# A fused decoder layer on one core: late cache copies, router logits and small reads each issued in another place

## The diff under test

The copies that GpSimd issued in the output projection are cut into ten parts, which SP issues in the NSA stage behind the tables of the pairs 2 to 11, with a semaphore of their own. The router's nine loads move to SP's queue in the output projection, behind its small reads and ahead of half 4 of w_o. TensorE makes the logits there too: the sample rows' and tile 0's between the products of block 2, tile 1's in block 3, those of the tiles 2 and 3 behind their transposes, all in bank 7. The router begins with DVE's adds. The 21 small reads of the last norm move from ACT's queue to GpSimd's.

```diff
                     eng.dma_start(tab[p % 2][:, h, :], W["tab_view"](2 * p + h)).then_inc(s[f"t_in{p % 2}"], 16)
+                copy_late(R, eng, p)
             eng.wait_ge(s["psA"], evA(SLOTS))
             eng.wait_ge(s["psB"], SLOTS)
             for n in range(4):
...
+def copy_late(R, eng, part):
+
+    I, O = R.i, R.o
+    last = DB - 1
     f4 = "r k h d -> r (k h d)"
+    if part == 2:
+        eng.dma_start(O[2][0, 0].rearrange(f4), R.proj[0:SEQ, C_KV:C_KV + 1024]).then_inc(R.copied_late, 16)
+    if part == 3:
+        eng.dma_start(O[4][0, 0].rearrange(f4), R.proj[0:SEQ, C_KV + 1024:C_KV + 1536]).then_inc(R.copied_late, 16)
+        eng.dma_start(O[3][0].rearrange("b r k h d -> (b r) (k h d)"), R.proj[SEQ:TOK, C_KV:C_KV + 1024]).then_inc(R.copied_late, 16)
+        for b in range(DB):
...
+    if 4 <= part < 7:
+        g = part - 4
+        win = DIL[g][0]
         keep = min(win, SEQ)
         for kv, c0 in enumerate((C_DK, C_DV)):
-            copy(O[6 + 2 * g][0, 0, :, kv].rearrange("r h d -> r (h d)"), R.proj[SEQ - keep:SEQ, c0 + g * 512:c0 + g * 512 + 512])
+            eng.dma_start(O[6 + 2 * g][0, 0, :, kv].rearrange("r h d -> r (h d)"),
+                          R.proj[SEQ - keep:SEQ, c0 + g * 512:c0 + g * 512 + 512]).then_inc(R.copied_late, 16)
...
+    if part == 7:
+        eng.dma_start(flat_rows(O[5], last, 0, 508, 16), flat_rows(I["cache_nsa_win"], last, 4, 512, 16)).then_inc(R.copied_late, 16)
+        eng.dma_start(flat_rows(O[7], last, 0, 124, 16), flat_rows(I["cache_dil0"], last, 4, 128, 16)).then_inc(R.copied_late, 16)
+    if part == 8:
+        eng.dma_start(flat_rows(O[9], last, 0, 508, 32), flat_rows(I["cache_dil1"], last, 4, 512, 32)).then_inc(R.copied_late, 16)
+    if part >= 9:
+        r0, r1 = 512 * (part - 9), min(512 * (part - 8), 2044)
+        if part == 11:
+            r1 = 2044
+        eng.dma_start(flat_rows(O[11], last, r0, r1, 32 if r1 < 2044 else 60), flat_rows(I["cache_dil2"], last, r0 + 4, r1 + 4, 32 if r1 < 2044 else 60)).then_inc(R.copied_late, 16)
+
+LATE = 1 + 2 + DB + 3 * 2 * (DB + 1) + 2 + 1 + 3
...
-            eng.wait_ge(R.copied, 16 * R.copies)
+            eng.wait_ge(R.copied, 16 * 4 * (DB - 1))
+            eng.wait_ge(R.copied_late, 16 * LATE)
 
...
+            eng.dma_start(W["wr"][:, :, 0:4], I["w_router_group"][0].rearrange("(k p) c -> p k c", p=P)).then_inc(R.router_in, 16)
+            eng.dma_start(W["wr"][:, :, 4:20], I["w_router_expert"][0].rearrange("(k p) c -> p k c", p=P)).then_inc(R.router_in, 16)
...
+            eng.dma_start(W["pair_no"][:, :], I["pair_no"]).then_inc(R.router_in, 16)
+            eng.dma_start(W["steps"][:, :], I["steps"]).then_inc(R.router_in, 16)
             for n in range(4, 16):
...
+
+            def logits(t, ready, count):
+                t0, n = TT[t]
+                if t == 0:
+                    pe.wait_ge(R.router_in, 144)
+                pe.wait_ge(s[ready], count)
+                for k in range(KT):
+                    last = pe.matmul(R.banks[7][0:n, 20 * t:20 * t + 20], R.xt[:, k, t0:t0 + n], W["wr"][:, k, :], start=(k == 0), stop=(k == KT - 1),
+                                     skip_group_check=True)
+                return last
...
+                    logits(0, "hT_done", 4)
+                if nb == 3 and t == 2:
+                    logits(1, "hT_done", 8)
             turn(2)
+            logits(2, "hT_done", 12)
             turn(3)
+            logits(3, "hT_done", 16)
 
         @block.vector
...
-            act.activation(R.xt[:, :, SEQ:TOK], R.banks[7][:, :].rearrange("p (k t) -> p k t", t=NS), ACT.Copy)
+            act.activation(R.xt[:, :, SEQ:TOK], R.banks[7][:, :].rearrange("p (k t) -> p k t", t=NS), ACT.Copy).then_inc(s["sT_done"], 1)
...
-
-        @block.gpsimd
-        def _(eng):
-            begin(eng)
...
-        def _(act):
-            act.dma_start(avg[:, :], I["avg"]).then_inc(s["fold_in"], 16)
+        @block.gpsimd
+        def _(eng):
+            eng.dma_start(avg[:, :], I["avg"]).then_inc(s["fold_in"], 16)
...
                 q = slice(32 * j, 32 * j + 32)
                 for i in range(2):
...
+                    eng.dma_start(fold[f"f{i}"][q, :, :], folded(R.pairs[i * TOK + SEQ:i * TOK + TOK, :], j)).then_inc(s["fold_in"], 16)
...
-
+                    eng.dma_start(fold[n][q, :, :], I[src][0, 1:2, :].rearrange("t (n j c) -> j t n c", j=4, c=P)[j].to_broadcast([NS, NB, P])).then_inc(s["fold_in"], 16)
+
+        @block.scalar
+        def _(act):
             def weigh(t):
...
-
-        @block.sync
-        def _(eng):
-            eng.dma_start(wr[:, :, 0:4], I["w_router_group"][0].rearrange("(k p) c -> p k c", p=P)).then_inc(s["in"], 16)
...
-            eng.dma_start(steps[:, :], I["steps"]).then_inc(s["in"], 16)
...
-            pe.wait_ge(s["in"], 144)
-            for t, (t0, n) in enumerate(TT):
-                for k in range(KT):
-                    last = pe.matmul(R.banks[t][0:n, 0:20], R.xt[:, k, t0:t0 + n], wr[:, k, :], start=(k == 0), stop=(k == KT - 1))
-                last.then_inc(s["ps"], 1)
...
             dve.drain()
             for t, (t0, n) in enumerate(TT):
-                dve.wait_ge(s["ps"], t + 1)
-                dve.tensor_tensor(lg[0:n, t, :], R.banks[t][0:n, 0:20], br[0:n, :], ALU.add)
+                dve.tensor_tensor(lg[0:n, t, :], R.banks[7][0:n, 20 * t:20 * t + 20], br[0:n, :], ALU.add)
...
-        phase_wo_norm(R, w_o, wo_at, load_gu, late_copies)
         with ExitStack() as c:
             W = {"gw": R.sb("gw", [P, 2, NTT], ctx=c), "own": R.sb("own", [P, 2, NGT], U32, ctx=c), "whose": R.sb("whose", [P, NX], I32, ctx=c)}
+            W.update({n: R.sb("rt_" + n, shape, ctx=c) for n, shape in (("wr", [P, KT, 20]), ("br", [P, 20]), ("first", [P, 16]), ("before", [P, P]),
+                                                                          ("real", [P, NTT]), ("pair_no", [P, 2 * NTT]), ("steps", [P, P + 2 * NE]))})
+            phase_wo_norm(R, W, w_o, wo_at, load_gu)
             phase_router(R, W)
             phase_experts(R, W, w_gu, w_dn, gu_at)
             phase_last_norm(R, W["gw"], outs)
```

More of the change, by code:

```diff
@@ L978, in copy_old_rows @@
     for g, (win, a) in enumerate(((128, 16), (512, 32), (2048, 128))):
[L979 to L988, removed]
-    f4 = "r k h d -> r (k h d)"
[L991 to L997, removed]
+        eng.dma_start(flat_rows(O[7 + 2 * g], b, 0, win - 4, a), flat_rows(I[f"cache_dil{g}"], b, 4, win, a)).then_inc(R.copied, 16)
@@ L2035, in folded, with phase_wo_norm @@
     return rows.rearrange("t (n j c) -> j t n c", j=4, c=P)[j]
-def phase_wo_norm(R, w_o, first, next_loads, begin):
+def phase_wo_norm(R, W, w_o, first, next_loads):
     nc, I = R.nc, R.i
@@ L2152, in _ @@
                     last.then_inc(s["sT_ps"], 1)
+                if nb == 2 and t == 2:
+                    logits(4, "sT_done", 1)
+                if nb == 2 and t == 3:
+                    logits(0, "hT_done", 4)
+                if nb == 3 and t == 2:
+                    logits(1, "hT_done", 8)
             turn(2)
+            logits(2, "hT_done", 12)
             turn(3)
+            logits(3, "hT_done", 16)
         @block.vector
@@ L2392, in _ @@
             eng.wait_ge(s["out"], 16 * 12)
-        @block.scalar
-        def _(act):
-            act.dma_start(avg[:, :], I["avg"]).then_inc(s["fold_in"], 16)
+        @block.gpsimd
+        def _(eng):
+            eng.dma_start(avg[:, :], I["avg"]).then_inc(s["fold_in"], 16)
             for j in range(4):
@@ L2511, in phase_router @@
     with ExitStack() as ctx:
-        wr = R.sb("wr", [P, KT, 20], ctx=ctx)
         lg = R.sb("lg", [P, NTT, 20], ctx=ctx)
-        br = R.sb("br", [P, 20], ctx=ctx)
-        first = R.sb("first_w", [P, 16], ctx=ctx)
-        before = R.sb("before_sb", [P, P], ctx=ctx)
+        br, first, before, real, pair_no, steps = (W[n] for n in ("br", "first", "before", "real", "pair_no", "steps"))
         ones = R.sb("ones_sb", [P, P], ctx=ctx)
-        real = R.sb("real_sb", [P, NTT], ctx=ctx)
-        pair_no = R.sb("pair_no_sb", [P, NP], ctx=ctx)
-        steps = R.sb("steps_sb", [P, P + 2 * NE], ctx=ctx)
         m1, m2, m3, pg = (R.sb(f"rt_m{i}", [P, NTT], ctx=ctx) for i in range(4))
@@ L2537, in phase_router @@
         own2 = R.sb("rt_own2", [P, NGT], ctx=ctx)
-        s = {n: R.sem("rt_" + n, ctx) for n in ("in", "ones", "ps", "to_exp", "exp", "picked", "counts", "placed", "table", "out")}
+        s = {n: R.sem("rt_" + n, ctx) for n in ("ones", "to_exp", "exp", "picked", "counts", "placed", "table", "out")}
         block = ctx.enter_context(nc.Block())
-        @block.sync
-        def _(eng):
-            eng.dma_start(wr[:, :, 0:4], I["w_router_group"][0].rearrange("(k p) c -> p k c", p=P)).then_inc(s["in"], 16)
-            eng.dma_start(wr[:, :, 4:20], I["w_router_expert"][0].rearrange("(k p) c -> p k c", p=P)).then_inc(s["in"], 16)
-            eng.dma_start(br[:, 0:4], I["b_router_group"].to_broadcast([P, 4])).then_inc(s["in"], 16)
```

(6 more changed lines are left out.)

30 lines of the change are left out of this document (16 added, 14 removed).

## The computation

```python
h = x * (1 + sc1) + sh1
mix, state = mixer(h @ w_in)              # NSA heads and dilated heads
a = mix @ w_o                             # output projection
x = layer_norm(ALPHA * x + (1 + g1) * a, ln_g[0], ln_b[0])
h = x * (1 + sc2) + sh2
lg = h @ w_rg + b_rg                      # 4 groups: router
le = h @ w_re + b_re                      # 16 experts, best 2 of the best group
x = layer_norm(ALPHA * x + (1 + g2) * hier_moe(h), ln_g[1], ln_b[1])
```

## The kernel as it stood

| | us |
|---|---|
| median of 3 runs | 3262.72 |
| lowest and highest run | 3252.4, 3265.66 |
| profiled execution | 3269.97 |
| its span, first to last instruction | 3268.6 |
| TensorE busy | 2623.1 (80%) |
| DVE, ACT, POOL busy | 651.6, 506.9, 466.6 |
| mean granted TensorE clock | 0.888 |

### Its profile

How to read it: one execution, slowest core, us unless ns; L and a number is a source line. 1 busy time by engine, 2 the same in 40 slices (tenths; PEclk the granted TensorE clock), 3 DMA queues, 4 the chain that set the end, 5 groups by cost and what they waited for, 6 DMA issues and landing times. The chain is left out here.

```text
span 3268.6 us, 39097 instructions
## 1 busy us (share of the span) xinstructions
PE 2623.1 (80%) x15984; PEld 1370.9 (42%) x15984; DVE 651.6 (20%) x1761; ACT 506.9 (16%) x1222; POOL 466.6 (14%) x718
## 2 busy tenths in 40 slices
PE   5599999999999647666596739986897599999950
PEld 2244444444444415544463525543444344444420
DVE  0100000000000002221231447751233211111107
ACT  1000000000000002322221426640000011111101
POOL 1000100100010131323100115543000000000000
PEclk8799999999999858878787869998897699999985
DMA  7764956847757353445296332139554389987733
GB/s 317 265 239 179 343 187 226 307 183 264 273 204 261 100 221 127 170 180 206 64 357 221 73 128 64 59 115 358 202 193 158 122 310 337 373 302 270 269 140 111
DMA packets 224561, 693.11 MB, mean 212 GB/s; under 512 B 28672, under 2 KB 45920, under 8 KB 197019
## 3 DMA queue, kind: packets, MB, share of 16 engines
q1 hardware_dynamic: 175972, 458.31, 39.1%
q0 software_dynamic: 42368, 220.94, 18.5%
q10 hardware_dynamic: 6048, 11.34, 1.0%
HBM read 664.01 MB, written 166.88 MB: 254 GB/s over the span
## 5 line engine op out<-in xcount | busy, mean ns | idle before, releaser
L425 PE MATMUL bank<-ring,xt 128*128 128x512 f32 (+1 forms) x2048 | 852.5, 577 | 19.6 <-PEq L435 11.6
L425 PEld LDWEIGHTS bank<-ring,xt 128*128 128x128 f32 x2048 | 378.9, 191 | 484.3 <-issue 472.2
L2794 PE MATMUL bank<-ring,hsT 128*128 128x512 f32 x768 | 339.1, 595 | 0.8 <-DVE hsT L2853 0.8
L2104 PE MATMUL bank<-ring,xt 128*128 128x512 f32 x512 | 226.7, 604 | 47.6 <-DMA ring<-in_w_o 47.6
L2794 PEld LDWEIGHTS bank<-ring,hsT 128*128 128x128 f32 x768 | 144.7, 191 | 174.4 <-issue 173.2
L459 DVE TENSOR_TENSOR mod<-bank,mod 128x512 f32 x4 | 2.8, 692 | 970.9 <-PE bank L214 970.9
L451 ACT ACTIVATE proj_stage<-bank 128x512 f32<-128x512 f32 (+2 forms) x80 | 41.1, 514 | 962.1 <-PE bank L425 941.9
L2813 PE MATMUL bank<-wd,hidT 128*128 128x512 f32 x384 | 171.2, 599 | 11.3 <-ACT hidT L2840 11.3
L2104 PEld LDWEIGHTS bank<-ring,xt 128*128 128x128 f32 x512 | 98.5, 194 | 171.0 <-issue 171.0
L471 POOL DMA_DIRECT2D proj<-proj_stage x64 | 35.1, 549 | 825.1 <-ACT proj_stage L451 825.1
L214 PE MATMUL bank<-ring,ct 128*32 128x512 f32 x768 | 104.3, 682 | 37.3 <-DMA ring<-in_w_ada 36.9
(11 more groups left out here) (462 smaller groups left out, 2654.8 us busy)
## 6 DMA issues: line engine op xcount, KB each, us to landing
ring<-in_w_ada SPq DMA_DIRECT2D x48, 2048.0 KB, 17.4
ring<-in_w_gate_up SPq DMA_DIRECT2D x48, 2048.0 KB, 9.9
out<-in_cache_dil POOLq DMA_DIRECT2D x8, 8176.0 KB, 42.6
ring<-in_w_in SPq DMA_DIRECT2D x30, 2048.0 KB, 9.2
wd<-in_w_down SPq DMA_DIRECT2D x24, 2048.0 KB, 9.4
ring<-in_w_o SPq DMA_DIRECT2D x16, 2048.0 KB, 11.3
ring<-in_cache_dil SPq DMA_DIRECT2D x16, 1024.0 KB, 13.8
rows<-in_cache_dil SPq DMA_DIRECT2D x16, 1024.0 KB, 12.2
```

Source lines behind the costliest of these rows:

```text
L425: mm = pe.matmul(R.banks[t][0:n, 0:width], R.xt[:, 8 * s + k, t0:t0 + n], R.ring[:, s, k, 0:width], start=(s == 0 and k == 0), stop=(s == ...
L2104: mm = pe.matmul(u_bank[u % 5][:, :], R.xt[:, k, t * P:(t + 1) * P], R.ring[:, sl + k // 8, k % 8, :], start=(k == 0), stop=(k == KT - 1))
L2794: last = pe.matmul(gu_bank[:, :], hsT[j % 2][:, 8 * half + k, :], R.ring[:, 2 * (j % 2) + half, k, :], start=(half == 0 and k == 0), stop= ...
```

## Expected

Limits differ by window: TensorE in NSA, late w_o data from two queues sharing the DMA engines in the projection, ACT's issuing in the last norm. 39.3 + 3.0 - 8.5 + 36.7 + 18 = 88.5 off 3262.7 gives 3174 us, range 3151 to 3204.

## Measured

Change in run time: -2.5%.

The changed kernel takes 3178.81 us (median of 4 runs, 3173.29 to 3188.33), the kernel before, run beside it, 3262.37 (3252.4 to 3265.66): a ratio of 0.9753, 95% interval 0.9728 to 0.9777. The forecast was 3174 with a range of 3151 to 3204. The gain is 83.6 us in place of 88.5. Two more sets of runs of the same text, on other chips, gave 0.9744 (0.9731 to 0.9758) and 0.9751 (0.9737 to 0.9764).

The account below looks back on a forecast made before the run.

Parts of the forecast that it names:

- (a): Output projection: TensorE's whole stall for w_o goes, 39.3 us, and the slow start behind it, 3.0 us.
- a slack of 11: Output projection: w_o halves through at 2252 against 2262.8 when TensorE asks; gone if the rate falls under some 300 GB/s.
- (b): Output projection: logits of tiles 4, 0 and 1 between products cost TensorE 8.5 us; tile 2 fits a 4.42 us wait.
- The first rival: Output projection: logits pull TensorE's clock down in mid-stage, costing 24.5 us in place of 8.5, 3190 us; chance 0.07.
- (c): Router: its reads and 29.3 us of matmuls vanish from the front, DVE chooses experts sooner; gain 36.7 us.
- (d): Last norm: a free ACT scales the first tile 20.2 us earlier, less 2 for the small reads; gain 18 us.
- The bounds are 0 and 7; I take 2, near the low one: Last norm: us by which the small reads on GpSimd's queue may push ahead of tile 0's data.
- 3180.8: Last norm: time at which tile 1's last part, issued at 3166.1, landed 14.7 us later; DVE wants it near 3187.
- the 11 us forecast: Last norm: sign of being right, ACT's first scaling comes 11 us after the phase's start.
- (e): Prompt NSA stage: the 20.5 MB of copies on SP's queue cost 0 us; bounds 0 and 18.
- The slower rival: NSA stage: slow copies on SP's in-order queue hold the next pair's tables and queries; 3352 us at 50 GB/s; chance 0.03.

## Review

### Why the prediction was right, and where not

*(a) The stall.* Right in place and size: no wait for w_o but the first (8.43 us at 2189.36), halves 4 and 5 issued at 2231.05 and not at 2288.45. They landed by 2244.9, 9 us before TensorE asked at 2253.95, where a slack of 11 was forecast. With the copies back, 46 us return.

*(b) Logits in the projection.* The price at full clock was exact, 8.48 against 8.5. Two things were off. The first rival, clock lost in mid-stage, was given 0.07 and all or nothing; it holds in part in two executions of three and costs 3.0 us in the mean. The profiled execution lost no clock there, and its four stages gained 86.6 of the 88.5. The 3.0 would make up most of the 4.9 us by which the gain of the medians fell short, but this is an estimate, since the other runs have no stages. And tile 2 does not fit the gap: it needs 5.13 us where 4.42 were free, since the clock falls in it (0.75 from 2447 to 2452) where 3.65 would do at 1.00, and it starts 0.74 late behind ACT's copy. DVE's last h of the first half is ready at 2450.49, the transposes begin at 2452.32, so 1.8 us are lost.

*(c) The router.* 37.0 against 36.7. DVE's five adds take 0.51 us together and the choice starts 0.9 us into the phase.

*(d) The last norm.* 16.4 against 18, and that it came so near is partly luck, because two errors point opposite ways. The step that failed is the small reads' cost, "The bounds are 0 and 7; I take 2, near the low one", and with it tile 1's "3180.8", 17 us after the start. ACT scaled tile 1 24.7 us after the start, 15.0 where no small reads stood beside it, and DVE stands 5.43 us for it. The three reads of tile 1 land 5.2 us apart in the changed kernel and 2.5 apart in the one with the small reads behind them.

The other error is in the reading of the earlier trace rows. SP issues two reads for tile 0, then three for tile 1, and in the kernel before they stand so:

```profile
3163.95 2.11 SPq L2378 DMA_DIRECT2D ring<-pairs  x4
3166.11 0.66 SPq L2380 DMA_DIRECT2D n_x<-x1d  x1
```

The read "issued at 3164.8, landed 10.1 us later, 3174.9" is the third of the four, so it is tile 1's. No row has tile 0's landing. Tile 1's reads landed 2.9 us apart (3175.0, 3177.9, 3180.8), so tile 0's last was there near 3172.0, by estimate, 8.1 us into the phase. From there a free ACT wins 23.2 us and not 20.2, and the small reads cost 23.2 - 16.4 = 6.8: some 1.2 at tile 0, scaled 9.3 us into the phase, and 5.43 at tile 1. It is for this reason that the scaling of tile 0 came before the 11 us forecast, although the small reads held it up. With the right landing and the 2 taken, the forecast for this stage would have been 21, 5 too much. The kernels that send them later say 6.6 in the mean, so the upper bound of 7 was the price. A share of 6.7% of a queue tells what its packets took, not how much slower the others move beside them.

*(e) NSA.* Right: 0, with pairs 20.4 us apart. The rate taken for the copies, 196 GB/s, was too low. It came from the earlier trace rows, where GpSimd's copy shared the engines with SP. In the kernel with the copies on GpSimd's queue in the NSA stage, a 4.18 MB copy landed in 14.9 us, 280 GB/s, and 56.6 extra MB on SP's went at some 345. The DMA share in the stage was 0.46, where 15 of 20.4 us, 0.74, had been forecast. The slack was larger than thought, so the error fell on the safe side. The slower rival is a real mechanism, but it took four and a half times the traffic ((16.3 + 56.6) / 16.3) to lose 65 us by it.

### What to carry to other kernels

Ask of each transfer which stage has idle DMA engines, move it there on a queue whose engine has no other work, and count its issues (0.5 us each) as work of that engine. Small reads that share the engines with large ones belong behind the large ones that are wanted first, whichever queue issues them. A short run of narrow matmuls between wide ones may cost more than itself: look at the duration of the group behind it, and in more than one execution.

### What was not expected of the hardware

- Loads of weights with 20 columns of moving data behind each ran at a granted clock of 0.50 for 29.3 us in the router and for 22.5 us at the end of the projection, with TensorE never idle in them; both stretches began with the clock already down. With the operands swapped (20 columns of weights, 256 moving), 7.08 us ran at 1.00, and so did the transposes before and behind.
- Whether the clock fell behind one tile of logits differed between executions of one text. Why is open; no run varied the number of narrow matmuls. Nor do narrow matmuls always keep it down: in five of the nine executions tile 3's logits, right behind transposes at 0.50, took 4.15 to 4.47 us and not 7.01, so the clock came back within them.
- 21 reads of 64 KB, 1.4 MB in all, took the rate of full DMA engines from 423 to 428 GB/s down to 258 for 16 us. No run tells whether the size of their pieces or their number does it.
